# Six query and key runs ahead of the first scores instead of five, the convolution's norm one turn sooner, one raw weight load ahead of a bias load

## The chip, the cores and the metric

One Trainium2 chip, one launch on all 8 cores. The metric is device time in microseconds (us) of the slowest core. Each core has TensorE (PE; its weight loads are shown apart, as PEld), VectorE (DVE), ScalarE (ACT), GpSimd (POOL) and SyncE (SP, which only issues transfers here). The engines run their own instruction lists in program order and meet at semaphores.

## The reference, cut to what matters

One layer of a streaming encoder, in float32. D_MODEL is 1024, there are 2048 prompt frames and 32 sample frames.

```python
z = rmsnorm(x, g_mix) @ w_in
q, k, v, u = jnp.split(z, ...)                  # 512, 512, 512, 1024 columns
o_attn = band attention, 8 heads x 64           # 64 frames see their own chunk and 8 before it,
                                                # softmax(q k^T / 8 + learned relative bias) v
o_conv = silu(layernorm(depthwise_conv31(a * sigmoid(g)) + b_dw))
x = x + concat([o_attn, o_conv]) @ w_out
x = x + (silu(h @ w_gate) * (h @ w_up)) @ w_down     # h = rmsnorm(x, g_ffn), 2816 wide
y = rmsnorm(x, g_final)
```

The new key, value and convolution rows are outputs too.

## The kernel before, in words

**Tiling.** Each core owns 256 prompt frames and 4 sample frames (260 columns, `W`), and computes keys and values for the 512 frames ahead of them as well. Activations lie as feature tiles of 128 partitions. Weights come as 96 units of 128 x 1024 (512 KB), through five slots (`SLOTS`). Each product is made of three float32r products: high x high, low x high, and high x low. `project` (L555 on) issues 8 matmuls of line L564 (weights' high, activations' high), 8 of L565 (weights' high, activations' low) and, after a wait for the unit's low part, 8 of L569. For units 10 to 24, all but 22, POOL loads the high part by a casting transfer (`load_high`, L501), ACT or DVE writes its negative (`negate`, L946 on ACT, L1472 on DVE), and POOL adds the raw unit onto that by an accumulating transfer (`add_raw`, L509). Unit 22 (`W_OUT + 2`, the only one in `RAW`) is instead loaded raw by SP (`load`, L386), its high part made by ACT (`high`, L941) and its low part by DVE (`lows`, L1237).

**The stage of the change.** After the values, queries and keys are projected in 16 *runs*: for each of four pairs of heads n, one run of queries (i = 0, 260 columns) and three of keys (256, 256 and 288 columns), in that order, but for the last pair in the order keys, keys, queries, keys. So runs 0, 4, 8 and 14 are queries, and run 15 ends the projection. Then for each of 16 (head, half of the frames) steps, and one step for the sample frames (at turn 15), there is a *turn*:

- PE `score(t)`: four matmuls (L728, L729) into one of the score buffers;
- DVE `shift(t)` (L1421): adds the bias, finds the row extreme;
- ACT `exponential(t)` (L1090, with the read of its accumulator);
- DVE `normalize(t)` (a reciprocal L1426 and a multiply L1428);
- PE `turn(t)` (L751, five transposes, into the same score buffer);
- ACT `copy_turned(t)` (L1106), which frees the buffer;
- PE `weigh(n)` (L766, 24 matmuls, values by shares), once in four turns, and ACT `take_high`, DVE `take_low` of its result.

Turns 0 to 11 use two score buffers in turn (`THREE = 11`), so `score(t)` waits until `copy_turned(t - 2)` is done. Turns from 12 on have a third buffer, the bank pair that the runs used before, so `score(12)` waits until all 16 runs are out of it; its pair of heads needs the pack of run 15 as well. `score(13)` uses the buffer of turn 10.

**The order, written out by hand.** `AHEAD` runs come ahead of `score(0)`; then in the loop over t in 0 to 10 each engine has its own list:

- PE: at `LN_MEAN` the column mean of the convolution (L791 in `column_mean`; it waits for the evacuation of run 13 and for DVE's `ln_total`), then `run(t + AHEAD)` if there is one, at `LN_VAR` the second column mean, `score(t + 1)`, `weigh` if due, `turn(t)`;
- ACT: `pack_high(t + AHEAD)` (L1081, four copies for queries; L1084, two for keys), `exponential(t + 1)`, `copy_turned(t)`, `take_high` if due, `negate` of a unit at t = 1, 2, 4, 5, and at t = `LN_MEAN - 1` the high part of unit 22 and four `ln_square` (L1120);
- DVE: at `LN_MEAN` four `ln_centre` (L1442) and the low part of unit 22, then `evacuate(t + AHEAD)` (L1368 queries, L1374 keys), `shift(t + 1)`, `pack_low(t + AHEAD)` (L1385, L1389), three convolution taps (L1284) while there are any, `normalize(t + 1)`, and at `LN_SUM` the three adds of `ln_total` (L1446 to L1448).

Ahead of the loop DVE puts three taps (`RUN_TAPS`) behind each of the first `AHEAD - 2` evacuations; ACT makes the packs of the first `AHEAD - 1` runs, then two `negate` (units 16 and 17), then `exponential(0)`, then the pack of the last early run.

**After the loop** PE waits for `out_lo` (the second `take_low`), does two small matmuls that nothing reads (`fill(FILL // 2)`, L842), then `score(12)`, `score(13)`, `turn(11)`, two more fill matmuls, `score(14)`, `turn(12)` and so on to the last `weigh`, and the output projection begins. ACT has the Ln and Exp of the convolution's norm (L1141, L1143) between `copy_turned(10)` and `exponential(12)`.

**SP's queue** (around L445 to L461) is one list too: bias loads of later heads, each behind a wait for the `shift` that frees its place, `send_k` behind run evacuations, `load(W_OUT + 2)` behind `unit_done >= 18` (run 11 done), the bias of head 6 behind `shift(8)` and `shift(9)`, then the cached keys, the last bias and the cached values. **POOL's queue** has after `add_raw(20)`: `load_high(23)` behind run 14, `add_raw(21)`, the three adds of the squares (L527), `load_high(24)` behind run 15, `add_raw(23)`, `add_raw(24)`.

The switch between the two regimes is these lines of PE's list:

```python
for r in range(AHEAD):
    run(r)
score(0)
for t in range(THREE):
    ...
    if t + AHEAD < RUNS:
        run(t + AHEAD)
    ...
    score(t + 1)
    ...
    turn(t)
```

Of the kernel before, what the change touches and what calls it, by code (L numbers as in the profile page):

```python
# [64 lines left out]
W_U, W_V, W_QK, W_OUT = 0, 8, 12, 20  # L65
# [13 lines left out]
WARM, FILL = 11, 4  # L79
# [10 lines left out]
RUNS = 4 * FT  # L90
K_COLS = [(0, 256), (256, 512), (512, NT)]
RUN_BANKS = (7, 4, 5)
AHEAD = 5

# [4 lines left out]
DVE_TAPS = len(V_TAPS)  # L101
TAPS_U, TAPS_RUN = 5, 52
RUN_TAPS, TURN_TAPS = 3, 3
LN_SUM, LN_MEAN, LN_VAR = 7, 9, 10
X_BANK = 5
LOG_EXP, SIGMOID, SILU = "natural_log_exp_and_others", "sigmoid_and_others", "silu_and_others"
W_S = DEC
# [38 lines left out]
def build(nc, w_units, x_u, x_h, x_t, consts, band_bias, cache_kT, cache_v, s_bias, ck_part, cv_part,  # L146
          y_out, k_out, v_out, vs_out, u_out, us_out, ck_out, cv_out):
    ctx = ExitStack()
    with ctx:
# [231 lines left out]
        @block.sync  # L381
        def _(sp):
            def load(n):
                if n >= SLOTS:
                    sp.wait_ge(unit_done, n - SLOTS + 1)
                sp.dma_start(w_raw[:, n % SLOTS, :], w_units[n]).then_inc(w_landed[n % SLOTS], 16)  # L386

            def loads(n0, n1):
                for n in range(n0, n1):
                    load(n)  # L390

            def load_bias(h):

                for p in range(2):
                    if h >= 2:
                        sp.wait_ge(shifted, TURN_OF[2 * (h - 2) + p] + 1)
                    sp.dma_start(bias(h)[:, p, :], band_bias[h, :, p, :]).then_inc(bias_in[2 * (h % 2) + p], 16)

            def load_last_bias():

                sp.wait_ge(tap_done, DVE_TAPS)
                sp.wait_ge(prod_added, GROUPS)
                sp.wait_ge(u_sent, 32)
                sp.dma_start(bias(H - 1), band_bias[H - 1]).then_inc(bias7_in, 16)

            def send_k(n):
                sp.wait_ge(run_evac, 4 * n + 4)
                sp.dma_start(k_out[n * P:(n + 1) * P, :], kT[:, n % 2, C_OWN:C_OWN + W]).then_inc(k_sent[n % 2], 16)

            sp.dma_start(xu[:, 0:2, :], x_u[:, 0:2, :]).then_inc(xu_in[0], 16)  # L410
            sp.dma_start(w_raw[:, 0, 0:D // 2], w_units[0, :, 0:D // 2]).then_inc(w0_landed, 16)
            sp.dma_start(xu[:, 2:4, :], x_u[:, 2:4, :]).then_inc(xu_in[1], 16)
            sp.dma_start(xu[:, 4:6, :], x_u[:, 4:6, :]).then_inc(xu_in[2], 16)
            sp.dma_start(w_raw[:, 0, D // 2:D], w_units[0, :, D // 2:D]).then_inc(w_landed[0], 16)
            sp.dma_start(xu[:, 6:8, :], x_u[:, 6:8, :]).then_inc(xu_in[3], 16)
            loads(1, 3)
            load(3)
            sp.dma_start(cst[:, C_BDW:C_ALL], consts[:, C_BDW:C_ALL]).then_inc(consts_in, 16)

            def load_halo(i):  # L420
                sp.dma_start(xh[:, 2 * i:2 * i + 2, :], x_h[:, 2 * i:2 * i + 2, :]).then_inc(xh_in[i], 16)

            load(4)
            load_halo(0)
            load(5)
            load_halo(1)
            load(6)
            load_halo(2)
            load(7)
            load_halo(3)  # L430
            loads(8, W_V + 2)
            sp.dma_start(xt_halo[:, :, :], x_t[:, 0:3, :]).then_inc(xt_in[0], 16)
            sp.dma_start(xt_mid[:, :], x_t[:, 3, :]).then_inc(xt_in[1], 16)
            sp.wait_ge(u_whole, FT)
            sp.dma_start(u_out, u[:, :, U_TAIL:U_TAIL + PAST]).then_inc(u_sent, 16)
            sp.dma_start(us_out, u[:, :, UW - OWN_S:UW]).then_inc(u_sent, 16)
            sp.dma_start(ck_out, ck_part).then_inc(sent, 16)
            sp.dma_start(cv_out, cv_part).then_inc(sent, 16)
            sp.wait_ge(unit_done, W_V + 2)
            load_bias(0)  # L440
            load_bias(1)
            sp.dma_start(sbias[:, :], s_bias).then_inc(cache_in[2], 16)

            sp.wait_ge(v_ready, VT - 1)
            sp.dma_start(v_out.rearrange("(t p) n -> p t n", p=P), v[:, 4:6, :]).then_inc(sent, 16)  # L445
            send_k(0)
            load_bias(2)
            send_k(1)
            load_bias(3)
            sp.wait_ge(vs_ready, 1)  # L450
            sp.dma_start(vs_out, v[0:OWN_S, VT - 1, :]).then_inc(sent, 16)
            load_bias(4)
            send_k(2)
            load_bias(5)
            load(W_OUT + 2)
            load_bias(6)

            sp.wait_ge(keys_done, 2 * FT)
            sp.dma_start(cache[:, 0:FT, 0:HALO], cache_kT).then_inc(cache_in[0], 16)
            load_last_bias()  # L460
            sp.dma_start(cache[:, FT:KD, 0:AW], cache_v).then_inc(cache_in[1], 16)  # L461
            send_k(3)
            loads(W_OUT + SLOTS, UNITS)
            for i in range(Y_DVE // Y_STEP):
                k0, k1 = Y_STEP * i, Y_STEP * (i + 1)
                sp.wait_ge(y_dve, i + 1)
                sp.dma_start(y_out[:, k0:k1, :], y_all[:, k0:k1, :]).then_inc(sent, 16)

            sp.wait_ge(k_sent[0], 32)
            sp.wait_ge(k_sent[1], 32)  # L470
            sp.wait_ge(u_sent, 32)
            sp.wait_ge(sent, 16 * 7)
# [70 lines left out]
        def _(pe):  # L543
# [275 lines left out]

            for r in range(AHEAD):  # L820
                run(r)
# [18 lines left out]
            def fill(n):  # L840
                for i in range(n):
                    pe.matmul(bank(6)[:, 0:P], ones_d[:, :], ident[:, :], start=True, stop=True)  # L842

            pe.wait_ge(out_lo, 2)
            fill(FILL // 2)
            score(12)
            score(13)
            turn(11)
# [89 lines left out]
        def _(act):  # L938
# [4 lines left out]
            def negate(n):  # L943

                act.wait_ge(hi_landed[n % SLOTS], 16 * cast_count(n))
                act.activation(w_lo[:, n % SLOTS, :], w_hi[:, n % SLOTS, :].bitcast(F32), ACT.Copy,  # L946
                               scale=-1.0).then_inc(negated, 1)

            def highs(n0, n1):
                for n in range(n0, min(n1, UNITS)):  # L950
                    if cast(n):
                        negate(n)
                    else:
                        high(n)
# [172 lines left out]
            for t in range(THREE):  # L1127
                if t + AHEAD < RUNS:
                    pack_high(t + AHEAD)
                exponential(t + 1)  # L1130
                copy_turned(t)
                if t >= 2 and pv_pair(t - 2) is not None:
                    take_high(pv_pair(t - 2))
                if t in NEGATE_AT:
                    negate(NEGATE_AT[t])
                if t == LN_MEAN - 1:
                    highs(W_OUT + 2, W_OUT + 3)
                    for k in range(FT):
                        ln_square(k)
            act.wait_ge(ln_var, 1)  # L1140
# [82 lines left out]
        def _(dve):  # L1223
# [8 lines left out]
            def lows(n0, n1):  # L1232
                for n in range(n0, min(n1, UNITS)):
                    if lo_engine(n) == "dve":

                        dve.wait_ge(hi_done, hi_count(n))
                        dve.tensor_tensor(w_lo[:, n % SLOTS, :], w_raw[:, n % SLOTS, :],  # L1237
                                          w_hi[:, n % SLOTS, :].bitcast(F32), ALU.subtract).then_inc(lo_done["dve"], 1)
# [201 lines left out]
            def ln_centre(k):  # L1440
                dve.wait_ge(ln_mean, 1)
                dve.tensor_tensor(y[:, k, :], y[:, k, :], bank(7)[:, 0:W], ALU.subtract).then_inc(ln_centred, 1)  # L1442
# [32 lines left out]
            for t in range(THREE):  # L1475
                if t == LN_MEAN:
                    for k in range(FT):
                        ln_centre(k)
                    lows(W_OUT + 2, W_OUT + 3)
                if t + AHEAD < RUNS:  # L1480
                    evacuate(t + AHEAD)
                shift(t + 1)
                if t + AHEAD < RUNS:
                    pack_low(t + AHEAD)
                taps(tapped, min(tapped + TURN_TAPS, DVE_TAPS))
                tapped = min(tapped + TURN_TAPS, DVE_TAPS)
                normalize(t + 1)
                if t >= 2 and pv_pair(t - 2) is not None:
                    take_low(pv_pair(t - 2))
                if t == 0:  # L1490
                    dve.wait_ge(vs_parts, 1)
                    vs = v[0:DEC, VT - 1, :]
                    dve.scalar_tensor_tensor(out=vs, in0=vs_low, scalar=rcol[0:DEC, VT - 1:VT], in1=vs, op0=ALU.mult,
                                             op1=ALU.add).then_inc(vs_ready, 1)
                if t == LN_SUM:
                    ln_total()
# [58 lines left out]
            for f in range(FF):  # L1555
                t = tmp[:, f % 3, 0:W]
# [142 lines left out]
```

## Time and profile before

| what | value |
|---|---|
| time, median of 3 runs | 393.24 us (392.75 to 393.56) |
| time of the profiled execution | 392.76 us |
| its span on the slowest core (0) | 390.9 us |
| spans of the 8 cores | 388.1 to 390.9 us |
| mean granted TensorE clock | 0.993 to 0.996 |
| busy, core 0 | PE 374.2 us (96%), DVE 241.1 (62%), ACT 223.7 (57%), POOL 106.8 (27%) |

The profiled execution's own time is 1.9 us more than its span. Times in the rows below are from the start of the span of core 0. A timeline row gives start, duration, engine, line, operation, output <- inputs, size and count; a bracket at its end is the idle time of the engine ahead of it and what ended it. Matmuls are pipelined: a matmul's duration is longer than the distance between two starts, so lengths of PE work are taken from start to start.

### The profile page before, as it was taken

Reading aid. Unit: us, or ns where it says so; the run is one execution under the profiler, and the core shown is the slowest. Engines: PE = TensorE matmul, PEld = TensorE weight load, DVE = VectorE, ACT = ScalarE, POOL = GpSimd, SP = SyncE. Lnnn points to the kernel's source line nnn. Section 1 sums busy time; section 2 is a strip of 40 time slices with the busy share of each in tenths; the row PEclk is TensorE's granted clock in tenths of the full one; section 3 lists DMA queues with packets and bytes.
Section 4 is the critical chain, followed back from the end, with each engine's and each line's share of the span. In section 5 each row is a group of like instructions: output and inputs, shape, how many; then the busy total and the mean of one; then the engine's idle time right before and its main releaser. Section 6 shows DMA issues by size and latency. Waiting matters only on the chain.

```text
span 390.9 us, 7188 instructions; the slowest of 8 cores (388.1 to 390.9 us)
## 1 busy us (share of the span) xinstructions
PE 374.2 (96%) x2886; PEld 354.8 (91%) x2886; DVE 241.1 (62%) x477; ACT 223.7 (57%) x378; POOL 106.8 (27%) x78
## 2 busy tenths in 40 slices
PE   7899999999999998899999999999999999999992
PEld 6799877899899997599999999999999999999991
DVE  3869984999897989626955445445435553452532
ACT  3486296865685677645875445554545455454431
POOL 2001111121120022000034443454354343354422
PEclk9999999999999999999999999999999999999998
DMA  7987779983889659707656566565655656566602
GB/s 172 335 280 206 229 50 281 271 194 108 202 212 271 187 153 281 169 0 208 224 165 203 171 185 193 174 195 174 186 191 169 198 170 193 189 207 190 215 36 109
DMA packets 23512, 73.73 MB, mean 189 GB/s; under 512 B 3604, under 2 KB 4244, under 8 KB 23352
## 3 DMA queue, kind: packets, MB, share of 16 engines
q1 hardware_dynamic: 19160, 58.32, 49.4%
q0 software_dynamic: 4032, 14.68, 16.2%
q8 instruction: 23, 0.38, 0.4%
q10 hardware_dynamic: 288, 0.28, 0.2%
q14 instruction: 9, 0.07, 0.1%
HBM read 71.07 MB, written 2.45 MB: 188 GB/s over the span
## 4 chain that ended last, share of the span: by engine, by line
PE 66%; DVE 12%; DMA 11%; issue 4%; ACT 4%; POOL 1%; POOLq 0%; SPq 0%; DVEq 0%
PE s_psum L564 8%; PE s_psum L569 8%; PE s_psum L565 8%; DMA w_hi<-w_units 7%; PE a_psum L565 6%; PE a_psum L564 6%; PE a_psum L569 6%; DVE y L1284 4%; PE r_psum L564 3%; PE r_psum L565 3%; PE r_psum L569 3%; DMA w_raw<-w_units 3%; PE o_psum L766 2%; DVE y L1306 2%; DMA xu<-x_u 2%
## 5 line engine op out<-in xcount | busy, mean ns | idle before, releaser
L490 POOL TENSOR_TENSOR w_lo<-w_raw,w_hi 128x1024 fp32r<-128x1024 f32 x32 | 78.5, 2452 | 136.1 <-ACT w_hi L941 136.1
L941 ACT ACTIVATE w_hi<-w_raw 128x1024 fp32r<-128x1024 f32 x81 | 85.6, 1058 | 46.2 <-DMA w_raw<-w_units 46.2
L1237 DVE TENSOR_TENSOR w_lo<-w_raw,w_hi 128x1024 fp32r<-128x1024 f32 x50 | 62.0, 1241 | 30.4 <-ACT w_hi L941 30.4
L564 PE MATMUL s_psum<-f_hi,w_hi 128*128 128x260 f32 x168 | 41.3, 283 | 0.0
L565 PE MATMUL s_psum<-f_lo,w_hi 128*128 128x260 f32 x168 | 41.3, 283 | 0.0
L1284 DVE SCALAR_TENSOR_TENSOR y<-u,cst,y 128x256 f32<-128x256 f32 x80 | 33.8, 480 | 0.7
L509 POOL DMA_DIRECT2D w_lo<-w_units x14 | 12.7, 909 | 78.3 <-ACT w_lo L946 67.3
L565 PEld LDWEIGHTS s_psum<-f_lo,w_hi 128*128 128x128 f32 x168 | 31.7, 188 | 0.0
L564 PEld LDWEIGHTS s_psum<-f_hi,w_hi 128*128 128x128 f32 x168 | 31.6, 188 | 0.0
L569 PE MATMUL s_psum<-f_hi,w_lo 128*128 128x260 f32 x168 | 23.5, 282 | 0.0
L564 PE MATMUL a_psum<-f_hi,w_hi 128*128 128x260 f32 x88 | 21.8, 285 | 0.0
L565 PE MATMUL a_psum<-f_lo,w_hi 128*128 128x260 f32 x88 | 21.6, 283 | 0.0
L565 PE MATMUL s_psum<-p_lo,w_hi 128*128 128x260 f32 x88 | 21.5, 283 | 0.0
L501 POOL DMA_DIRECT2D w_hi<-w_units x14 | 10.8, 773 | 39.2 <-PE a_psum L569 34.6
L564 PE MATMUL s_psum<-p_hi,w_hi 128*128 128x260 f32 x88 | 21.5, 281 | 0.0
L564 PE MATMUL a_psum<-a_hi,w_hi 128*128 128x256 f32 (+3 forms) x80 | 21.5, 298 | 0.0
L569 PEld LDWEIGHTS s_psum<-f_hi,w_lo 128*128 128x128 f32 x168 | 21.5, 188 | 0.0
L1203 ACT ACTIVATE p_hi<-tmp 128x260 fp32r<-128x260 f32 x22 | 9.3, 421 | 21.0 <-DVE tmp L1566 21.0
L565 PE MATMUL a_psum<-a_lo,w_hi 128*128 128x256 f32 (+3 forms) x80 | 20.8, 291 | 0.0
L1084 ACT ACTIVATE kp<-kT 64x256 fp32r<-64x256 f32 x24 | 10.0, 416 | 17.6 <-DVE kT L1374 17.3
L1199 ACT ACTIVATE tmp<-tmp 128x260 f32<-128x260 f32 x22 | 9.3, 424 | 16.4 <-DVE tmp L1559 16.3
L1559 DVE TENSOR_TENSOR tmp<-s_psum,rstd 128x260 f32<-128x260 f32 x10 | 4.3, 429 | 23.1 <-PE s_psum L569 23.1
(337 smaller groups left out, 1071.0 us busy)
## 6 DMA issues: line engine op xcount, KB each, us to landing
w_raw<-w_units SPq DMA_DIRECT2D x81, 512.0 KB, 4.7
w_hi<-w_units POOLq DMA_DIRECT2D x14, 512.0 KB, 10.4
w_lo<-w_units POOLq DMA_DIRECT2D x14, 512.0 KB, 8.0
comb<-band_bias SPq DMA_DIRECT2D x14, 320.0 KB, 7.6
xh<-x_h SPq DMA_DIRECT2D x4, 482.0 KB, 7.7
xt_halo<-x_t SPq DMA_DIRECT2D x1, 1536.0 KB, 12.2
xu<-x_u SPq DMA_DIRECT2D x4, 318.0 KB, 7.5
cache<-cache_kT SPq DMA_DIRECT2D x1, 1024.0 KB, 8.2
```

Of the source, the lines that this page charges most:

```text
L490: pool.tensor_tensor(w_lo[:, n % SLOTS, :], w_raw[:, n % SLOTS, :], w_hi[:, n % SLOTS, :].bitcast(F32), ALU.subtract).then_inc(lo_done["po ...
L501: pool.dma_start(w_hi[:, n % SLOTS, :], w_units[n]).then_inc(hi_landed[n % SLOTS], 16)
L509: pool.dma_start(w_lo[:, n % SLOTS, :], w_units[n], accum_op=ALU.add).then_inc(lo_landed[n % SLOTS], 16)
L564: pe.matmul(out, wh, hi(k), start=start and k == kts[0], stop=False)
L565: pe.matmul(out, wh, lo(k), start=False, stop=False)
L569: last = pe.matmul(out, wl, hi(k), start=False, stop=stop and k == kts[-1])
L941: act.activation(w_hi[:, n % SLOTS, :], w_raw[:, n % SLOTS, :], ACT.Copy).then_inc(hi_done, 1)
L1084: last = act.activation(kp[half(e), n % 2, e, c0:c1], kT[half(e), n % 2, c0:c1], ACT.Copy)
L1199: act.activation(tmp[:, f % 3, 0:W], tmp[:, f % 3, 0:W], ACT.Silu).then_inc(silu_done, 1)
L1203: act.activation(p_hi[:, f, :], tmp[:, f % 3, 0:W], ACT.Copy).then_inc(phi, 1)
L1237: dve.tensor_tensor(w_lo[:, n % SLOTS, :], w_raw[:, n % SLOTS, :], w_hi[:, n % SLOTS, :].bitcast(F32), ALU.subtract).then_inc(lo_done["dve ...
L1284: dve.scalar_tensor_tensor(out=y[:, c, 0:OWN], in0=u[:, c, t:t + OWN], scalar=w, in1=y[:, c, 0:OWN], op0=ALU.mult, op1=ALU.add).then_inc(t ...
```

## The change

Four edits. `AHEAD` goes from 5 to 6. The norm's three places go one turn sooner (`LN_SUM`, `LN_MEAN`, `LN_VAR`), and a new constant `RAW_LOW = 9` keeps the high part of unit 22 at t = 8 on ACT and its low part at t = 9 on DVE, where both were. SP issues the raw load of unit 22 ahead of the bias load of head 5 instead of behind it. The two fill matmuls ahead of `score(12)` are gone.

```diff
-AHEAD = 5
+AHEAD = 6
...
-LN_SUM, LN_MEAN, LN_VAR = 7, 9, 10
+LN_SUM, LN_MEAN, LN_VAR, RAW_LOW = 6, 8, 9, 9
...
             send_k(2)
+            load(W_OUT + 2)
             load_bias(5)
-            load(W_OUT + 2)
             load_bias(6)
...
             pe.wait_ge(out_lo, 2)
-            fill(FILL // 2)
             score(12)
             score(13)
             turn(11)
...
+                if t == RAW_LOW - 1:
+                    highs(W_OUT + 2, W_OUT + 3)
                 if t == LN_MEAN - 1:
-                    highs(W_OUT + 2, W_OUT + 3)
                     for k in range(FT):
                         ln_square(k)
...
                 if t == LN_MEAN:
                     for k in range(FT):
                         ln_centre(k)
+                if t == RAW_LOW:
                     lows(W_OUT + 2, W_OUT + 3)
```

## Rows read from the trace of the kernel before

**Rows 1.** Windows of core 0: length, busy time by engine, PEclk, DMA share, GB/s.

```profile
core 0: us, PE busy (x) PEld busy (x) DVE busy (x) ACT busy (x) POOL busy (x), PEclk, DMA share, GB/s
109.60:149.10 39.50, 39.48 (x322) 37.08 (x323) 35.06 (x91) 26.24 (x55) 7.90 (x11) 1.00 0.76 201
149.10:168.00 18.90, 15.36 (x161) 11.05 (x159) 12.91 (x36) 14.05 (x31) 1.76 (x2) 1.00 0.80 198
```

**Rows 2.** Waits of PE, 94 to 170 us: total, times, longest.

```profile
PE s_psum L728 <- ACT pT L1106: 1.2, 2, 0.7
PE a_psum L728 <- DVE kp L1389: 1.1, 1, 1.1
PE s_psum L751 <- DVE probs L1428: 0.3, 2, 0.2
PE s_psum L728 <- DVE kp L1389: 0.3, 1, 0.3
```

**Rows 3.** Timeline of PE: scores 10 to 14, run 15, the second column mean, the fill.

```profile
143.17 0.34 PE L728 MATMUL s_psum<-kp,q_hi 128*128 128x384 f32 x1
...
144.22 0.38 PE L564 MATMUL a_psum<-a_hi,w_hi 128*128 128x288 f32 x1
...
147.50 0.63 PE L791 MATMUL r_psum<-tmp,ones_c 128*128 128x260 f32 x2
147.77 0.53 PE L728 MATMUL s_psum<-kp,q_hi 128*128 128x384 f32 x1
...
149.09 0.61 PE L842 MATMUL o_psum<-ident,ones_d 128*128 128x128 f32 x4
150.82 0.41 PE L728 MATMUL a_psum<-kp,q_hi 128*128 128x384 f32 x1 [1.12 <-DVE kp L1389]
...
151.53 0.44 PE L728 MATMUL s_psum<-kp,q_hi 128*128 128x384 f32 x1
...
154.11 0.44 PE L728 MATMUL s_psum<-kp,q_hi 128*128 128x384 f32 x1 [0.73 <-ACT pT L1106]
```

**Rows 4.** Timeline of DVE: shift 10, the pack of run 15, shift 12.

```profile
143.95 0.82 DVE L1421 CUSTOM_DVE_ANT_0 probs<-s_psum,comb 128x640 f32<-128x640 f32 x1 [0.15 <-PE s_psum L729]
...
149.82 0.85 DVE L1389 TENSOR_TENSOR kp<-kT,kp 64x256 fp32r<-64x256 f32 x2
...
151.68 0.82 DVE L1421 CUSTOM_DVE_ANT_0 kT<-a_psum,comb 128x640 f32<-128x640 f32 x1
```

**Rows 5.** Timeline of ACT: copy 10, exponential 12, copy 11.

```profile
150.79 0.68 ACT L1106 ACTIVATE pT<-s_psum 128x640 f32<-128x640 f32 x1
...
152.55 0.83 ACT L1090 ACTIVATE kT<-kT,stats 128x640 f32<-128x640 f32 x1 [0.35 <-DVE stats L1421]
...
153.38 0.68 ACT L1106 ACTIVATE pT<-s_psum 128x640 f32<-128x640 f32 x1
```

**Rows 6.** Timeline of DVE: evacuations of runs 8, 9, 12, 13, and ln_total.

```profile
113.52 0.42 DVE L1368 SCALAR_TENSOR_TENSOR qT<-a_psum,rstd 128x260 f32<-128x260 f32 x1
...
118.41 0.42 DVE L1374 TENSOR_TENSOR kT<-a_psum,rstd 128x256 f32<-128x256 f32 x1
...
132.64 0.42 DVE L1374 TENSOR_TENSOR kT<-a_psum,rstd 128x256 f32<-128x256 f32 x1
...
136.18 0.42 DVE L1446 TENSOR_TENSOR ssum<-y 128x260 f32<-128x260 f32 x1
...
137.44 0.42 DVE L1374 TENSOR_TENSOR kT<-r_psum,rstd 128x256 f32<-128x256 f32 x1
```

**Rows 7.** Timeline of ACT: negates of units 16 and 17.

```profile
94.84 2.01 ACT L946 ACTIVATE w_lo<-w_hi 128x1024 fp32r<-128x1024 f32 x2
```

**Rows 8.** DMA issues of 97.2 to 97.7 and of 140.3 to 141 us, to landing.

```profile
w_lo<-w_units POOLq DMA_DIRECT2D x1, 512.0 KB, 12.5
...
cache<-cache_v SPq DMA_DIRECT2D x1, 1024.0 KB, 18.5
```

## The prediction

> **What bounds the kernel now.** The busy table of the page gives TensorE 96%, so I looked for the places where it is not dense. The windows show two regimes [rows 1]: from 109.6 to 149.1 us it is busy 39.48 of 39.50 us, and from 149.1 to 168 only 15.36 of 18.90. In the first, every turn of the attention has a projection run as cover; in the second the runs are used up and the turns go at the speed of a chain over four engines. PE's waits [rows 2] name what the change aims at: 1.1 us for the pack of the last run ahead of score 12, and, in the other three, 0.5 us of the 1.2 for a copy (0.7 of it lies ahead of score 14), 0.3 for normalize and 0.3 for a pack, all but a trace of it at the front. The timelines [rows 3 to 5] then show what the last covered turn looks like. Behind 168 us PE is nearly dense to the end, and nothing there waits for a clock of its own, so a delay in the second regime goes to the end whole.
>
> The sum is made against the profiled execution, 392.76 us (span 390.9 plus 1.9 around it); the median of the runs shown is 393.24, which is 0.5 us more. About 0.2% (0.8 us) is what a measurement of this kernel can tell from no change.
>
> **The chain that a turn without a run has to walk.** A score buffer comes back only through shift, exponential and copy. Each link stands in a row. Score 10 starts at 143.17 and shift 10 at 143.95, DVE having waited for it: 0.78 us [rows 3, 4]. Shift 12 starts at 151.68 and its exponential at 152.55: 0.87 us; exponential to copy, 153.38: 0.83; copy to the next score, 154.11: 0.73 [rows 3 to 5]. ACT's list has exponential(t + 1) ahead of copy(t), so score(t + 2) can't start earlier than 0.78 + 0.87 + 0.83 + 0.73 = 3.21 us after score(t + 1). PE's own work in that time, without a run, is a score and a turn, 1.05 us (143.17 to 144.22 [rows 3]). A run of 288 columns takes 3.28 us (144.22 to 147.50) and covers the rest almost exactly; that is why the dense stretch is dense.
>
> **Six runs ahead, and no fill at the end.** No work goes away but two fill matmuls; run 5 moves ahead of score 0, every later run moves one turn up, and turn 10 loses run 15.
> - *The end.* Before, from the start of score 10 to that of score 13, in PE's order: 8.36 us (143.17 to 151.53 [rows 3]). In it are run 15 (3.28), the second column mean (0.27, to 147.77) and 1.73 us between the fill's start and score 12, which the fill and the 1.1 us wait make up. After, run 15 and the mean lie ahead of score 10, and score 10 to 11 and 11 to 13 walk the chain: 2 x 3.21 = 6.42 us. Run 15 and the mean moved ahead cost 3.55 there. So score 13 comes 3.55 + 6.42 - 8.36 = 1.6 us later. The wait for the pack of run 15 and the fill do go (1.73), but that stall was nearly free: had the pack been ready, score 13 would have waited for copy 10 (start 150.79, so 151.52 [rows 5]) all the same. In their place stand about 2.2 us idle ahead of score 11 (copy 9) and 1.5 ahead of score 13 (copy 10). Bounds: 1.3, if each link is 0.15 us cheaper, to 2.2.
> - *The norm one turn sooner.* The column mean waits for ln_total and then for the evacuation of run 13 behind it on DVE. From the evacuation of run 12 to that of 13 DVE needs 4.80 us (132.64 to 137.44, of it ln_total 1.26 from 136.18 [rows 6]). Before, the second weigh of 2.3 us lay between run 13 and the mean and hid this. After, the mean follows turn 7 at once, the weigh coming a turn later: DVE takes up the evacuation of run 12 some 0.8 us behind PE (a pack and a take_low lie ahead of it), so evacuation 13 ends 0.8 + 4.8 + 0.4 = 6.0 us after run 12, and PE has run 13, a score and two turns to do, 5.1 us. I take +0.9; bounds 0 (DVE never behind) and 1.3 (the whole of ln_total). All behind the mean on PE waits: run 14, score 9, the weigh.
> - *The front.* The waits of 0.3 (pack), 0.5 (copy) and 0.3 (normalize) go, since run 5 lies under them [rows 2]. But DVE has three more taps (1.3 us), an evacuation and a pack ahead of normalize 0, and ACT the two negates of 2.0 us [rows 7] behind one more pack of queries, just ahead of exponential 0. And the slow turn of DVE, that with the pack of queries (113.52 to 118.41, 4.89 us, against PE's turn of some 4.05 [rows 6]), came before right ahead of the first weigh, which gave DVE 2.3 us to catch up. After, it lies in turn 2, and the weigh still in turn 4: I find PE waiting 0.55 us for normalize 2 and 0.85 for normalize 3. Net -0.3; bounds -1.9 (all of PE's gaps and drains from 95 to 110 go, nothing comes) and +1.0.
> - *The packs' buffer.* The pack of run 8 now must wait for score 3 in the same turn. Score 3 follows run 8 on PE by 0.6 us, while DVE evacuates: 0.1 us, in the front's bounds.
>
> **What is hidden.** The negates end 3.4 us later, so do POOL's next casting and adding transfers behind them. The low part of unit 17 took 12.5 us to land [rows 8]; from 100.7 that is 113.2, and run 9 wants it at about 114.1: nothing, with 0.9 us to spare. The part of units 18 and 19 has 3 us or more. At the other end load_high(23) and add_raw(21) come some 3 us sooner in POOL's list and load_high(24) 1. The high and low part of unit 22 stay in their turns: the high one now follows a pack of queries, exponential 9 and copy 8, so DVE gets to its low part only when run 15 is about over; cover for its 1.2 us is run 15 (3.3), and it costs some 0.1. Its raw load one step up SP's queue: run 11 is done a whole score ahead of the shift for which the bias load of head 5 waits, so neither is held up: nothing either way. The cached values follow shift 9, 3 us later: landed 18.5 us after issue [rows 8], from 143.5 to 162.0, and wanted at 162.6 plus the delay: nothing.
>
> **Sum.** 1.6 + 0.9 - 0.3 = +2.2 us: 392.8 + 2.2 = 395.0 us. Taken from the median it would be 395.4; I stay with 395.0. By the bounds: -0.6 (1.3 + 0 - 1.9) to +4.5.
>
> **Rivals.**
> - *The front pays (faster).* If DVE is never behind, in turns 1 to 3 or at the mean, the front gives back 1.9 us and the mean costs nothing; it is faster from the point where the end costs under 1.1. That is decided at copy 9, which would have to end some 0.8 us sooner than the chain lets it, so that the end costs 0.8. For it: the removed wait and fill, 1.7 us, stand on the path in the chain view. Against: each link of 3.21 us is in a row, and nothing shortens one. That gives 392.8 - 1.9 + 0.8 = 391.7. Chance 0.08.
> - *A wash.* Gains at the front and a small wait at the mean leave the end's 1.6 alone or less: 392.6 to 394.0. Against: the weigh that gave DVE time has not moved along. Chance 0.16.
> - *The granted clock falls.* PE would be idle 3.7 us out of some 5.5 behind turn 9, with no fill between. In this trace the clock stays at full speed, 1.00, through the second regime with waits up to 1.1 us [rows 1, 2]; nothing here shows it with gaps of 2 us. At half of it (1.2 instead of 2.4 GHz) PE's work of the next few us, two scores, a turn and half a weigh (about 2.5 us on the chain), takes twice as long: 397.5. Chance 0.06. The Trainium skill, "TensorE: Matmul & The Clock Gate", Part 1 on the clock gate, says that activity releases the throttle and idleness brings it back, which speaks against taking the fill away just where the gaps grow; the trace agrees so far only in that a well-filled stage has the full clock.
> - *A transfer becomes the wait.* Unit 17's low part, 0.9 us to spare, with two bias loads beside it; at 14 us instead of 12.5 run 9 waits 0.6, and the mean's wait comes later by as much: 395.6 to 396.5. Chance 0.08.
> - *The forecast:* the chain without cover costs more than the stall that it removes. Chance 0.62.
>
> **How the numbers follow.** The likeliest case with its own bounds is 394.0 to 396.6. The range takes in the upper half of the wash and most of the transfer case: 393.3 to 397.0. Faster by over 0.2% (under 392.5): 0.08, the first rival. Within 0.2%: 0.16, the wash. Slower: 0.62 + 0.06 + 0.08 = 0.76.
>
> **What would show it.** In the profile after: no wait for kp ahead of score 12, but a wait of about 2.2 us for copy 9 ahead of score 11 and one of 1.5 for copy 10 ahead of score 13; a wait of up to 1 us for an evacuation ahead of the first column mean; waits of 0.5 to 0.9 us for normalize in turns 2 and 3, that for the copy in turn 1 gone; the start of score 14 some 2.2 us later. I am wrong if score 11 starts within 0.5 us of turn 9's end, or if PE reaches score 10 more than 1.5 us sooner than 146.7.

## The result, and the profile after

The changed kernel took 396.25 us (median of 6 runs) against 393.0 before: the ratio is 1.0065, 95% interval 1.0038 to 1.0092, or 2.6 us slower (1.5 to 3.6). The ratio leaves out executions in which the cores of one die ran at a lower granted clock (here one of 418.34 us), and it is the ratio, not the 3.25 us between the medians, on which the size rests. A second sample, beside new runs of the kernel before, gave 1.0070 (1.0037 to 1.0102). The forecast was +2.2 and 395.0 us, with a range of 393.3 to 397.0. Both intervals lie above 1, so the sign is settled; the size is good to about a microsecond.

PE's waits on core 0 of the changed kernel, 90 to 170 us (engine, what waited, for whom: total, times, longest), to be held against [rows 2]:

```profile
PE s_psum L728 <- ACT pT L1105: 3.9, 3, 1.9
PE s_psum L751 <- DVE probs L1428: 1.5, 5, 0.4
...
PE r_psum L791 <- DVE kT L1374: 0.7, 1, 0.7
...
PE s_psum L728 <- DVE kp L1389: 0.4, 1, 0.4
```

The 1.1 us for the pack of run 15 is gone. What stands in its place is larger: 3.9 us for copies instead of 1.2, five waits for normalize instead of two, and a new one ahead of the first column mean. Where they stand is in the timeline of PE on the same core, which answers to [rows 3]:

```profile
136.52 0.71 PE L791 MATMUL r_psum<-ssum,ones_c 128*128 128x260 f32 x2 [0.72 <-DVE kT L1374]
...
143.47 0.38 PE L564 MATMUL a_psum<-a_hi,w_hi 128*128 128x288 f32 x1
...
146.99 0.53 PE L728 MATMUL s_psum<-kp,q_hi 128*128 128x384 f32 x1
...
150.39 0.44 PE L728 MATMUL s_psum<-kp,q_hi 128*128 128x384 f32 x1 [1.92 <-ACT pT L1105]
...
151.55 0.42 PE L728 MATMUL a_psum<-kp,q_hi 128*128 128x384 f32 x1
...
153.71 0.44 PE L728 MATMUL s_psum<-kp,q_hi 128*128 128x384 f32 x1 [1.34 <-ACT pT L1105]
...
156.20 0.44 PE L728 MATMUL s_psum<-kp,q_hi 128*128 128x384 f32 x1 [0.64 <-ACT pT L1105]
```

Run 15 starts at 143.47, now ahead of score 10 (146.99). Score 11 waits 1.92 us, score 12 (151.55, the row with a_psum) nothing, score 13 1.34 us. The timeline of ACT on this core names both copies, and answers to [rows 5]:

```profile
148.83 0.83 ACT L1089 ACTIVATE probs<-probs,stats 128x640 f32<-128x640 f32 x1 [0.54 <-DVE stats L1421]
...
149.66 0.68 ACT L1105 ACTIVATE pT<-s_psum 128x640 f32<-128x640 f32 x1
...
152.15 0.83 ACT L1089 ACTIVATE probs<-probs,stats 128x640 f32<-128x640 f32 x1 [1.54 <-DVE stats L1421]
...
152.98 0.68 ACT L1105 ACTIVATE pT<-s_psum 128x640 f32<-128x640 f32 x1
```

Exponential 10, copy 9 and 0.73 us later score 11; exponential 11, copy 10 and 0.73 us later score 13. ACT itself sat idle for 1.54 us in between: nobody is busy here, it is one chain.

**Where the time came from.** The cores start this stage at times that differ by a microsecond and more between executions, so spans don't show a difference of 2 us well. The distances between marks on PE do. The table gives, from the starts in PE's timelines, run 0 to score 5, to 10, 11, 13, 14, and to the first matmul of the output projection. Each line is one core of the execution named. Behind score 5 all its cores agree within 0.03 us where the granted clock stays up. Up to score 5 about half do in these two kernels, and the others are later, by up to 1.2 us before and 1.8 after; the mean of the eight cores up to there is 36.40 us before and 39.26 in the changed kernel's first execution, a difference (2.86) like that of the table (2.89).

| kernel (core) | run 0 to score 5 | 5 to 10 | 10 to 11 | 11 to 13 | 13 to 14 | to output | sum |
|---|---|---|---|---|---|---|---|
| before (3) | 36.04 | 25.89 | 4.59 | 3.76 | 2.58 | 13.93 | 86.79 |
| changed, second sample (0) | 38.93 | 27.36 | 3.40 | 3.32 | 2.49 | 13.93 | 89.43 |
| norm's turns as before (0) | 38.93 | 26.11 | 3.23 | 3.32 | 2.48 | 13.93 | 88.00 |
| no run in turn 8 (1) | 38.92 | 25.13 | 4.60 | 3.76 | 2.58 | 13.93 | 88.92 |
| the same, clock fallen (0) | 38.95 | 26.75 | 4.60 | 3.76 | 2.58 | 13.92 | 90.56 |
| no run in turn 5 (1) | 38.94 | 23.90 | 4.60 | 3.75 | 2.58 | 13.92 | 87.69 |
| copies 9, 10 first (0) | 38.91 | 27.37 | 2.28 | 3.29 | 3.87 | 13.94 | 89.66 |
| taps late (0) | 38.93 | 26.38 | 3.23 | 3.32 | 2.49 | 13.93 | 88.28 |

The sum grows by 2.64 us, as much as the time. It reads: +2.89 up to score 5, of which 2.93 is run 10, now ahead of it (a run of 256 columns), so the front gives nothing, -0.04. Then +1.47, which is run 15 for run 10 (3.27 against 2.93), the second column mean now ahead of score 10 (0.25), and what is left, 0.9 us, wait and drain at the first. (A drain is the last matmul running out ahead of a wait, some 0.2 us here that dense work hides; a bracket does not count it.) Then -1.19 and -0.44 with the run and the stall gone, and -0.09. All of it reaches the output projection.

**The clock.** On five of the eight cores of this execution the granted clock fell behind the first of the two gaps. The windows of core 2 show it, PEclk being the last but two:

```profile
148.00:150.00 2.00, 1.10 (x8) 1.10 (x9) 1.62 (x6) 1.12 (x4) 0.00 (x0) 1.00 1.01 299
150.00:152.00 2.00, 1.17 (x7) 0.77 (x5) 0.98 (x4) 1.34 (x3) 0.00 (x0) 0.60 1.02 285
152.00:154.00 2.00, 1.78 (x7) 1.78 (x8) 1.41 (x4) 1.72 (x5) 0.00 (x0) 0.50 1.00 303
154.00:156.00 2.00, 2.00 (x9) 1.76 (x8) 1.75 (x5) 1.30 (x3) 0.00 (x0) 0.50 0.97 326
```

0.50 is the lower of the two levels, 1.2 GHz. Before, that core had score 14 to output in 13.94 us and score 13 to 14 in 2.58; here they took 14.71 and 3.29. That is 1.6 us lost on core 2; core 7 lost 1.3 in the same place and the other three 0.5 or less behind score 11. Core 2 was also the slowest of this execution. In the profiled execution of the second sample only core 5 fell, by 0.2 us.

### The profile page after: what moved, and what is told of

Its sections match the earlier page's. It is cut to its first block, busy times and chain, and to the rows that moved or that the text cites. A ratio compares the mean times of both kernels' runs of the same rounds, so it can differ in the third digit from the quotient of the medians.

```text
span 393.8 us, 7180 instructions; the slowest of 8 cores (391.8 to 393.8 us)
## 1 busy us (share of the span) xinstructions
PE 377.2 (96%) x2882; PEld 357.5 (91%) x2882; DVE 242.5 (62%) x477; ACT 225.1 (57%) x378; POOL 105.6 (27%) x78
## 4 chain that ended last, share of the span: by engine, by line
PE 80%; DVE 6%; DMA 5%; issue 3%; ACT 3%; POOLq 0%; POOL 0%; SPq 0%; DVEq 0%
PE s_psum L564 9%; PE s_psum L569 9%; PE s_psum L565 9%; PE a_psum L565 6%; PE a_psum L564 6%; PE a_psum L569 6%; PE r_psum L564 3%; PE r_psum L565 3%; PE r_psum L569 3%; DMA w_raw<-w_units 3%; PE o_psum L766 2%; PE o_psum L565 2%; PE o_psum L564 2%; PE o_psum L569 2%; DMA xu<-x_u 2%
## 5 line engine op out<-in xcount | busy, mean ns | idle before, releaser
L490 POOL TENSOR_TENSOR w_lo<-w_raw,w_hi 128x1024 fp32r<-128x1024 f32 x32 | 77.4, 2418 | 136.9 <-ACT w_hi L940 136.9
```

Source lines behind the costliest of these rows:

```text
L490: pool.tensor_tensor(w_lo[:, n % SLOTS, :], w_raw[:, n % SLOTS, :], w_hi[:, n % SLOTS, :].bitcast(F32), ALU.subtract).then_inc(lo_done["po ...
```

## The experiments

Three costs were to be told apart: the turn left without a run, the norm's early mean, and the front that gives nothing back; beside them the clock. Each was measured beside new runs of the kernel before, and its ratio is against those.

**1. The norm's turns put back.**

```diff
-LN_SUM, LN_MEAN, LN_VAR, RAW_LOW = 6, 8, 9, 9
+LN_SUM, LN_MEAN, LN_VAR, RAW_LOW = 7, 9, 10, 9
```

> The changed kernel with the norm's turns put back (sum 7, mean 9, variance 10); the six runs ahead, the load order and the missing fill stay. Theory (three separate costs: a turn without cover at the end, a wait ahead of the first column mean, a front that gives a little back): the 0.7 us wait for the evacuation of run 13 goes, since a weigh again lies ahead of the mean, and the waits for copy 9 and copy 10 stay at 1.9 and 1.1 to 1.3 us; 0.7 us less than the changed kernel, so some 1.8 us more than before. Rival (the early norm is what costs): it falls back to the time before, within 0.5 us. Rival (the mean's wait is absorbed later): the same as the changed kernel.

Measured: 393.52 us, ratio 1.0036 (1.0024 to 1.0048), 1.4 us more than before. The timeline of PE on core 0 has both column means and scores 10 to 13:

```profile
140.62 0.60 PE L791 MATMUL r_psum<-ssum,ones_c 128*128 128x260 f32 x2
...
144.23 0.34 PE L728 MATMUL s_psum<-kp,q_hi 128*128 128x384 f32 x1
...
147.46 0.44 PE L728 MATMUL s_psum<-kp,q_hi 128*128 128x384 f32 x1 [0.69 <-ACT pT L1105]
...
150.78 0.44 PE L728 MATMUL s_psum<-kp,q_hi 128*128 128x384 f32 x1 [1.33 <-ACT pT L1105]
```

No wait ahead of the first mean. Score 10 to 11 is 3.23 us, the forecast chain of 3.21; the second mean now lies inside it and costs nothing. The early norm is therefore 1.4 of the 2.6 us in the table (1.25 between scores 5 and 10, 0.18 behind), twice what I expected of it, since it also moved a matmul out of a gap. The other 1.2 us belong to the six runs ahead.

**2. No run in turn 8.** Six runs ahead until turn 7; turns 9 and 10 have their runs as before.

```diff
+SKIP = 8
+def due(t):
+    return None if t == SKIP else t + AHEAD - (t > SKIP)
...
-                if t + AHEAD < RUNS:
-                    run(t + AHEAD)
+                if due(t) is not None:
+                    run(due(t))
```

and the same for `pack_high`, `evacuate` and `pack_low`, with the norm's turns as in experiment 1.

> Six runs ahead up to turn 7, no run in turn 8, where the second weigh of 2.3 us stands, then run 14 in turn 9 and run 15 in turn 10 as before the change; the norm's turns as before. Theory (what costs is which turn is left without a run): turn 8 has 3.4 us of PE work of its own against a chain of 3.2, so no wait appears there; the waits for copy 9 and copy 10 vanish, the 1.1 us wait for the pack of run 15 is back, and only the front's gain of about 0.6 us is left: 0.3 to 0.8 us less than before. Rival (six runs ahead cost by themselves, through VectorE's and ScalarE's fuller front or through the buffers): it stays 1 us or more over the kernel before.

Measured: 395.99 us, ratio 1.0083 (1.0067 to 1.0100). My expectation fell, and so, it seemed, had the theory. The timelines say why. Core 0:

```profile
136.25 0.44 PE L735 MATMUL s_psum<-kp,q_hi 128*128 128x384 f32 x1 [1.92 <-ACT pT L1112]
...
137.03 3.82 PE L773 MATMUL o_psum<-pT,v 128*64 128x256 f32 x24
```

Core 1:

```profile
136.75 0.44 PE L735 MATMUL s_psum<-kp,q_hi 128*128 128x384 f32 x1 [1.92 <-ACT pT L1112]
...
137.53 2.38 PE L773 MATMUL o_psum<-pT,v 128*64 128x256 f32 x24
```

In PE's list the weigh stands behind score 9, and score 9 is what waits for copy 7. I had counted the work of a turn as cover wherever it stands in it. The wait is the same 1.92 us as ahead of score 11 in the changed kernel. And the weigh behind it took 3.82 us on core 0 and 2.38 on core 1.

**3. The gap of turn 8 filled.** Experiment 2 with this at t = 8, into a bank that is free, read by nothing:

```diff
+                if t == SKIP:
+                    gap_fill(8)
                 score(t + 1)
```

> No run in turn 8, as in the second experiment, with 8 matmuls that nothing reads in the 1.9 us gap ahead of score 9. Theory (on four of the eight cores the granted clock fell to half behind that gap and the weigh took 3.5 to 4.0 instead of 2.3 us): with the gap filled every core keeps the full clock, score 5 to score 10 takes 25.1 us on all eight instead of 26.7 on four, and the time is 1.0 to 1.6 us less than the unfilled version, so some 2 us more than before. Rival (the slow weigh has another cause, a clash on the memories): it stays slow on some cores and the time within 0.4 us of the unfilled version.

Measured: 394.43 us, ratio 1.0032 (1.0015 to 1.0048). The windows of core 0, 134 to 142 us, in experiment 2 and here:

```profile
134.00:142.00 8.00, 6.08 (x40) 4.15 (x37) 4.87 (x13) 3.25 (x8) 0.00 (x0) 0.79 0.41 116
```

```profile
134.00:142.00 8.00, 7.86 (x68) 6.68 (x67) 6.31 (x16) 4.97 (x11) 0.00 (x0) 1.00 0.57 165
```

Score 5 to score 10 took 26.7 to 26.8 us on four cores of experiment 2 and 25.1 on the others; here it is 25.1 on all eight. So a 1.9 us gap with a weigh behind it cost 1.6 us through the clock on the cores where it fell, and eight small matmuls save it. The ratio falls by 0.5% (2 us), more than the 1.0 to 1.6 us expected, but each ratio is uncertain by 0.17%, so the 1.6 us of the distances is the better figure.

**4. The gaps of the changed kernel filled**, 8 such matmuls ahead of score 11 and 6 ahead of score 13.

```diff
+                if t == THREE - 1:
+                    gap_fill(8)
                 score(t + 1)
...
             score(12)
+            fill(6)
             score(13)
```

> The changed kernel with matmuls that nothing reads in its two gaps: 8 ahead of score 11, 6 ahead of score 13 (some 0.22 us each). Theory: the gaps are real idle time behind a chain on the other engines, so 3.1 us of added TensorE work cost nothing, and the granted clock stays at 1.00 on every core from 148 to 158 us, where five of eight cores of the changed kernel fell to about half; the cores that fell win 0.3 to 0.8 us, the time of the slowest core 0 to 0.8 less than the changed kernel. Rival (TensorE itself is late there): up to 3 us more. Rival (the clock is the main cost): back to within 0.5 us of the kernel before.

Measured: 394.72 us, ratio 1.0070 (1.0055 to 1.0085), the same as the changed kernel. Core 2 in the window of the two gaps:

```profile
148.00:158.00 10.00, 9.22 (x72) 8.55 (x70) 7.73 (x20) 7.11 (x16) 0.54 (x2) 1.00 1.03 333
```

PE is busy 9.22 of 10 us, where core 0 of the changed kernel had 6.10. All eight cores are at 1.00, and the distances are those of the changed kernel (3.41, 3.32, 2.48): 3 us of added PE work cost nothing, so the gaps are slack behind a chain. The time did not fall measurably, though. What the clock costs the whole time here is therefore open below some 0.3%: the ratios are alike, but their intervals are 0.15 to 0.3% wide on either side, and in 6 of the 10 executions of the changed kernel that the two ratios rest on the slowest core was one with a mean granted clock of 0.984 to 0.986, while with the gaps filled no core of any execution is under 0.992. The 2.64 us of the table are there with the clock at 1.00, so it is not needed to explain the change.

**5. The two small edits on the kernel before.**

```diff
-            fill(FILL // 2)
             score(12)
...
+            load(W_OUT + 2)
             load_bias(5)
-            load(W_OUT + 2)
```

> The kernel before with the two small edits alone: no fill ahead of score 12, unit 22 loaded ahead of the bias of head 5. Theory: score 12 starts when the pack of run 15 is done, at the same time as before, the wait growing from 1.1 to some 1.6 us; the load has time to spare either way: no difference, within 0.3 us. Rival: the missing fill lets the clock fall and costs 0.5 us or more; or the fill lay on the path and 0.5 us are won.

Measured: 392.52 us, ratio 1.0005 (0.9990 to 1.0019). Score 12 on core 0:

```profile
148.82 0.41 PE L728 MATMUL a_psum<-kp,q_hi 128*128 128x384 f32 x1 [1.57 <-DVE kp L1388]
```

The wait takes over the fill's place, 1.57 for 1.12 us, as forecast, and the granted clock stays at 1.00 from 144 to 160 us on all eight cores. Behind score 5 the distances between marks stay on seven cores. On core 4 score 14 to the output took 14.81 us instead of 13.93: DVE waited 1.01 us there for a weight unit's transfer ahead of `negate`, and so PE 0.80 for normalize. It is one core of one execution, and the whole time shows nothing of it; whether the load's new place has a part in it isn't shown.

**6. No run in turn 5**, behind the first weigh, `SKIP = 5`.

> Six runs ahead up to turn 4, no run in turn 5, then one run a turn as in the kernel before, so that turns 9 and 10 have their runs; the norm's turns as before. The weigh of 2.3 us stands in turn 4 between score 5 and score 6. Theory (a turn without a run costs what of the chain of 3.2 us is not under other TensorE work between two scores): between score 5 and score 6 stand 0.6 + 2.3 + 0.5 = 3.4 us, so nothing is lost there, the front gives nothing, and the time is that of the kernel before within 0.5 us. Rival (six runs ahead cost by themselves): 1 us or more over the kernel before, wherever the turn without a run lies.

Measured: 393.12 us, ratio 1.0014 (0.9995 to 1.0033), between theory and rival and nearer to the theory. The table has +0.9. PE on core 3:

```profile
121.27 0.77 PE L758 MATMUL s_psum<-ident,probs 128*128 128x128 f32 x5
...
122.83 0.45 PE L735 MATMUL s_psum<-kp,q_hi 128*128 128x384 f32 x1 [0.79 <-ACT pT L1112]
```

The weigh does cover the chain up to normalize, but turn 4 stands behind the weigh in PE's list, and copy 4 behind turn 4: the 0.7 us of the copy stay bare. Copy 4 also has to wait for the weigh by the code, since both use the same matrix, so putting the turn first would not help; that was not tried. A turn without a run costs by its place: 1.9 us of wait in turns 8 and 10, 0.8 in turn 5.

**7. Copies 9 and 10 ahead of exponentials 10 and 11 in ACT's list**, on the changed kernel.

```diff
+                if t >= COPY_FIRST:
+                    copy_turned(t)
                 exponential(t + 1)
-                copy_turned(t)
+                if t < COPY_FIRST:
+                    copy_turned(t)
```

> The changed kernel with ScalarE's copies 9 and 10 ahead of exponentials 10 and 11 instead of behind them. Theory (score 11 and score 13 wait for a copy that stands in ScalarE's list behind the next exponential): score 11 comes 1.3 us or more sooner; turn 10 then waits for normalize 10, which the exponential now 0.1 us later sets, so from score 10 to score 13 it is 5.5 to 6.2 us instead of 6.7: 0.5 to 1.2 us less than the changed kernel. Rival (the chain is bound by VectorE, or the copy waits for its turn matrix anyway): no change within 0.3 us.

Measured: 396.23 us, ratio 1.0084 (1.0052 to 1.0115): no gain. PE on core 3:

```profile
147.87 0.44 PE L729 MATMUL s_psum<-kp,q_hi 128*128 128x384 f32 x1 [0.79 <-ACT pT L1106]
...
149.60 0.76 PE L752 MATMUL s_psum<-ident,probs 128*128 128x128 f32 x5 [0.88 <-DVE probs L1432]
...
152.76 0.77 PE L752 MATMUL s_psum<-ident,probs 128*128 128x128 f32 x5 [0.74 <-DVE probs L1432]
...
155.04 0.44 PE L729 MATMUL s_psum<-kp,q_hi 128*128 128x384 f32 x1 [1.07 <-ACT pT L1106]
```

Score 10 to 13 falls from 6.72 to 5.57 us, as expected, and 13 to 14 grows from 2.49 to 3.87. The waits moved to normalize and to copy 11. On three cores (2, 4 and 7) the granted clock fell besides: on core 4 it was 0.50 from 156 to 158 us, and score 14 to the output took 15.48 us. Two scores in flight give two chains that close on each other; speeding the one link gives it to the next mark.

**8. Three taps taken out of the front**, on experiment 1, and **9.** the same on experiment 6.

```diff
-                if r < AHEAD - 2:
+                if r < AHEAD - 3:
```

> The kernel of the first experiment (norm's turns as before the change) with VectorE's taps ahead of score 0 back at nine instead of twelve; the three others are done in the turns. Theory (the front gives nothing back because VectorE is fuller there): the waits for normalize in turns 2 and 3 (0.4 us each, with their drains some 1.2 us in all) go or halve, score 5 comes 0.5 to 1.2 us sooner after run 0, and all of it reaches the end. Rival (the waits come from the pack of queries in turn 2 alone): nothing changes within 0.3 us.

> No run in turn 5, as above, and nine taps ahead of score 0. Theory: both effects add, so this is 0.5 to 1.2 us less than the kernel before, the only arrangement of six runs ahead that gains. Rival: as the kernel before, within 0.3 us.

Measured: 393.74 us, ratio 1.0030 (0.9999 to 1.0061), and 393.68 us, 1.0025 (1.0007 to 1.0042). Run 0 to score 5 is 38.93 and 38.95 us, unchanged, so nothing is gained: both theories fell, and experiment 9 missed its rival's 0.3 us too, being 1.0 us over the kernel before. PE on core 0 of experiment 8:

```profile
109.22 0.77 PE L751 MATMUL s_psum<-ident,probs 128*128 128x128 f32 x5 [0.40 <-DVE probs L1428]
114.10 0.77 PE L751 MATMUL s_psum<-ident,probs 128*128 128x128 f32 x5 [0.41 <-DVE probs L1428]
...
132.40 0.34 PE L728 MATMUL s_psum<-kp,q_hi 128*128 128x384 f32 x1
...
133.22 0.77 PE L751 MATMUL s_psum<-ident,probs 128*128 128x128 f32 x5
...
136.72 0.34 PE L728 MATMUL s_psum<-kp,q_hi 128*128 128x384 f32 x1
...
146.65 0.71 PE L791 MATMUL r_psum<-tmp,ones_c 128*128 128x260 f32 x2 [1.42 <-POOL tmp L527]
```

The two waits for normalize, in turns 2 and 3, are there to the hundredth with or without the taps. The timelines of ACT and DVE on this core say what stands ahead of the first of them:

```profile
95.69 2.01 ACT L945 ACTIVATE w_lo<-w_hi 128x1024 fp32r<-128x1024 f32 x2
97.79 0.83 ACT L1089 ACTIVATE probs<-probs,stats 128x640 f32<-128x640 f32 x1
```

```profile
98.74 0.17 DVE L1426 RECIPROCAL stats<-stats 128x1 f32<-128x1 f32 x1 [0.99 <-ACT probs L1089]
...
108.61 0.55 DVE L1428 TENSOR_SCALAR probs<-probs,stats 128x640 f32<-128x640 f32 x1
109.08 0.42 DVE L1368 SCALAR_TENSOR_TENSOR qT<-a_psum,rstd 128x260 f32<-128x260 f32 x1
```

DVE stood idle for 0.99 us until exponential 0 was done, which stands behind the two negates in ACT's list, and was idle as long in experiment 1: there the taps cost nothing. From 98.74 it works without a pause to the end of normalize 2 (108.61 and 0.55 us), for which turn 2 waits. The pack of queries cannot be the cause of that wait, as the queries of run 8 are evacuated only behind it (109.08); it can be that of the wait in turn 3. What taking away the negates or that pack would give, no run shows.

The later taps cost 0.28 us in turn 7: DVE has three taps ahead of normalize 7 where experiment 1 has two, turn 7 starts 0.82 us behind score 8 instead of 0.59, and from score 8 to 9 it is 4.32 us instead of 4.03. The second mean now waits 1.42 us for POOL's squares, but inside a turn without a run, and score 10 to 11 stays at 3.23.

**10. The changed kernel again.**

> The changed kernel again, for a second sample beside this chip's runs of the kernel before. Theory: by the segments between marks 2.6 us more than before where the clock stays up, and up to 1.6 us more on a core where it falls: 2.3 to 3.5 us over the kernel before. Rival (the first measurement was an outlier): within 1.5 us of the kernel before.

Measured: 396.25 us, ratio 1.0070 (1.0037 to 1.0102). No arrangement of six runs ahead beat the kernel before.

## Why the forecast came out as it did, step by step

- **The end**, forecast +1.6 (bounds 1.3 to 2.2): from the start of run 15 (143.47) to that of score 10 are 3.52 us that moved ahead, and score 10 to 13 takes 6.72: 3.52 + 6.72 - 8.36 = +1.9, less 0.09 at score 14. The two waits were put at 2.2 and 1.5 us and are 1.92 and 1.34, each with some 0.2 us of drain. The chain of 3.21 us is 3.23 in experiment 1. In the changed kernel its first walk took 3.40, as score 10 directly behind a column mean starts with a slower matmul (0.53 instead of 0.34 us). That the old 1.1 us stall was nearly free held: it and 0.6 us of fill went, and score 13 is no sooner for it.
- **The early norm**, forecast +0.9: the wait is 0.72 us, with its drain 0.9 in the table. But the step missed that the second mean, 0.25 us and free where experiment 1 has it, behind turn 9 in a turn without a run, is no longer free ahead of score 10, and the slower start of that score; experiment 1 puts the whole at 1.4. The forecast charged the 0.27 to the end instead, so the sum is less wrong than the term, by luck.
- **The front**, forecast -0.3: -0.04. The waits for the copy and the pack went on most cores; those for normalize in turns 2 and 3 came, at 0.40 and 0.42 instead of 0.55 and 0.85. Of the reasons that I gave, the three more taps on DVE are ruled out by experiments 8 and 9. The two negates ahead of exponential 0 stand in the rows ahead of the wait in turn 2, and the slow turn of DVE with the queries only ahead of that in turn 3. And where DVE came late to the stage, as on core 0, normalize made turns 0 and 1 wait too (0.37 and 0.17 us).
- **Hidden at no cost**: transfers, the raw load's place and the missing fill. No wait for a transfer stands in PE's list above, and experiment 5 has the load and the fill at nothing in the whole time, with one core of eight delayed by a transfer.
- **The rival of the clock** had a chance of 0.06. It did happen, on five of eight cores in one execution and one in another, with gaps of 1.9 and 1.3 us. It was priced at 2.5 us; the two cores that lost most lost 1.6 and 1.3. Its price in the whole time of this change can't be told from nothing (experiment 4), while behind a gap with a weigh it was 1.6 us (experiment 3). The Trainium skill, "TensorE: Matmul & The Clock Gate", Part 1 on the clock gate, has the rule that idleness brings the throttle back; these traces agree, with 0.50 behind the gap of 1.92 us on core 2. The chance was too low: that the clock holds through 1.1 us says little about 1.9.
- **The sum**: +2.2 against +2.6. The terms that were too low are the front (0.25) and the end (0.2, most of it the slower start of score 10). The 395.0 us lies 1.25 under the measured median: 0.4 of it is the sum, 0.24 the lower start (392.76 for 393.0), and the rest scatter, as the ratio's 2.6 against the medians' 3.25 shows.

## What to carry to other kernels

Work that is independent of a latency chain is worth most where the chain is bare. Taking a unit of it from the last covered turn to a place where the engine is busy anyway lays the chain bare, even if a visible stall goes with it (1.2 us net here); ask what the next instruction would have waited for had the stall not been there. Cover counts only if it stands, in the engine's own list, between the event that starts the chain and the instruction that waits for its end; work behind that instruction, or a step of the chain queued behind the cover, does not count. Distances between marks on one engine, repeated over eight cores, resolve 0.1 us where whole times scatter by 1.

## What the runs showed of the hardware that was not expected

Two cores with the same gap of 1.92 us differed: on core 0 the 24 matmuls of the weigh behind it took 3.82 us and on core 1 2.38, at a granted clock of 0.79 and 1.00 in the window from 134 to 142 us. Eight small matmuls in the gap, 1.8 us of work, made all eight cores alike.
